# First tile's convolution inputs projected first, weight conversions issued in portions

### What does this kernel compute?

```python
def trunk_layer(x, conv_hist, ssm_state, win_k, win_v, ...):
    proj = jnp.einsum('bld,de->ble', x, w_in)          # columns: z | x,B,C | dt | q | k | v
    z, xbc, dt_raw, q, k, v = jnp.split(proj, in_proj_split_points(), axis=-1)
    xbc_hist = jnp.concatenate([conv_hist.astype(xbc.dtype), xbc], axis=1)
    conv = conv_b
    for i in range(CONV_W):                            # 4 taps, causal
        conv = conv + conv_w[i] * xbc_hist[:, i:i + seq]
    xbc = jax.nn.silu(conv)
    xs, bm, cm = jnp.split(xbc.astype(f32), [...], axis=-1)
    dt = jax.nn.softplus(dt_raw.astype(f32) + dt_bias.astype(f32))
    y, new_ssm = ssd_scan(xs, dt, a, bm, cm, ssm_state.astype(f32))
    y = gated_rms_norm(y + d_skip[:, None] * xs, z, ssm_norm_w)
    o = band_attention(q, k, v, slopes, attn_sinks)    # prompt: window of 128 keys and own chunk
    # sample stream: window_step_attention over the cached keys and its own
    mix = jnp.einsum('ble,ed->bld', jnp.concatenate([y, o], axis=-1), w_out)
    h = layer_norm(DEEPNORM_ALPHA * x + mix, ln1_g, ln1_b)
    ff = jnp.einsum('blf,fd->bld', jax.nn.silu(h @ w_gate) * (h @ w_up), w_down)
    y = layer_norm(DEEPNORM_ALPHA * h + ff, ln2_g, ln2_b)
    return y, new_conv, new_ssm, new_k, new_v
```

### What was edited?

For tile 1 (with the sample stream, tile 0) the four x pieces are loaded and projected first, in the order of `FIRST`, and each pair of their columns is convolved right after it; then come k, v, dt, q and z. The stage `ini`, which transposes the sample stream's cached keys and state, moves from the start to behind dt and signals a semaphore of its own. GpSimd no longer issues all 34 conversions in a row: ten are issued, then the loads of tile 2's first six ring buffers (`load_again`), then twelve more; the twelve of the down pieces are issued at the `gu` stages of tile 1. SyncE's loads begin six pieces later for that, and the load of the normalization's rows (`cf[:, L1G:]`, 2 MB) moves to the place ahead of piece 13 of tile 1. The parts left out below give `ini`'s semaphore its name, pick buffers by count, and replace a wait of the same kind on VectorE.

```diff
--- before
+++ after
@@ -21,6 +21,7 @@
 NPC, RING = 43, 6
 P_Z, P_Q, P_KV, P_X, P_G, P_D = 0, 2, 4, 5, 9, 31
+FIRST = (5, 6, 7, 8, 4, 2, 3, 0, 1)
 def interleave(main, side, first=0):
...
@@ -277,18 +278,33 @@
         def projections(t):
             out = [("kvh", t, 0)]
-            tiles = [0, 1] if t == 1 else [t]
-            for st, n in (("z", 2), ("q", 2), ("k", 1), ("v", 1), ("kvo", 1), ("hal", 1), ("x", 4)):
+            for st, n in (("z", 2), ("q", 2), ("k", 1), ("v", 1), ("dt", 1), ("kvo", 1), ("hal", 1), ("x", 4)):
+                if st != "kvo" or t == LAST:
+                    out += [(st, t, i) for i in range(n)]
+            return out
+
+        def first_projections():
+
+            out = [("kvh", 1, 0), ("hal", 0, 0), ("hal", 1, 0)]
+            before_ = []
+            for i in range(4):
+                out += [("x", 0, i), ("x", 1, i)]
+                for u in (0, 1):
+                    for c in (2 * i, 2 * i + 1):
+                        out += [("cv", u, c)] + [("cs",) + p for p in before_]
+                        before_ = [(u, c)]
+            out += [("halo", 0, 0), ("halo", 1, 0)] + [("cs",) + p for p in before_]
+            for st, n in (("k", 1), ("v", 1), ("dt", 1), ("kvo", 1), ("q", 2), ("z", 2)):
                 for i in range(n):
-                    out += [(st, u, i) for u in tiles if st != "kvo" or u in (0, LAST)]
-                if st == "v":
-                    out.append(("dt", t, 0))
+                    out += [(st, u, i) for u in (0, 1) if (st, u) not in (("kvo", 1), ("dt", 0))]
+                if st == "dt":
+                    out.append(("ini", 0, 0))
             return out
         def norm2(t):
             return [(t, b) for b in range(4)] + ([(0, 0)] if t == 1 else [])
-        ORDER = [("xb", 0, 0), ("xb", 1, 0), ("ini", 0, 0), ("xt", 0, 0)] + [("xt", 1, c) for c in range(4)]
+        ORDER = [("xb", 0, 0), ("xb", 1, 0), ("xt", 0, 0)] + [("xt", 1, c) for c in range(4)]
         left = []
         for t in range(1, NT + 1):
             side = list(left)
@@ -301,13 +317,13 @@
                 if t == 2:
                     side += [("hts", 0, 0), ("ha", 0, 0)]
                 side += [("ha", t - 1, 0)]
-            proj = projections(t) if t < NT else []
+            proj = first_projections() if t == 1 else projections(t) if t < NT else []
             ORDER += interleave(proj, side, 1) if proj else side
             conv = []
-            for u in ([0, 1] if t == 1 else [t] if t < NT else []):
+            if 1 < t < NT:
                 for c in range(9):
-                    conv += [("cv", u, c)] if c < 8 else [("halo", u, 0)]
-                    conv += [("cs", u, c - 1)] if c else []
+                    conv += [("cv", t, c)] if c < 8 else [("halo", t, 0)]
+                    conv += [("cs", t, c - 1)] if c else []
             gu = [("gu", t - 1, i) for i in range(11)] if t > 1 else []
             ORDER += interleave(gu, conv) if gu else conv
             if t + 1 < NT:
@@ -343,12 +359,12 @@
         LOADS, load_no, slot_sum = [], {}, []
         for it in range(1, NT + 1):
-            for t, ws in ((it, range(P_G)), (it - 1, range(P_G, NPC))):
+            for t, ws in ((it, range(P_G) if it > 1 else FIRST), (it - 1, range(P_G, NPC))):
                 if 1 <= t < NT:
                     for w in ws:
                         n = load_no[(t, w)] = len(LOADS)
                         LOADS.append((t, w))
-                        slot_sum.append((slot_sum[n - RING] if n >= RING else 0) + 16 * (n >= P_G))
+                        slot_sum.append((slot_sum[n - RING] if n >= RING else 0) + 16 * (n >= P_G + RING))
         def group(w):
@@ -359,8 +375,8 @@
         def piece_here(e, t, w):
             n = load_no[(max(t, 1), w)]
-            if n < P_G:
-                e.wait_ge(d_first[w], 16)
+            if n < P_G + RING:
+                e.wait_ge(d_first[w], 16 if n < P_G else 32)
             else:
                 e.wait_ge(d_slot[n % RING], slot_sum[n])
@@ -422,7 +438,7 @@
             def store(w):
                 piece_here(e, 1, w)
-                e.dma_start(out=wscr_v[w], in_=slots[w % RING][:]).then_inc(d_store[w], 16)
+                e.dma_start(out=wscr_v[w], in_=slots[slot_of(1, w)][:]).then_inc(d_store[w], 16)
             def load_x(t):
                 for b in range(4):
@@ -431,13 +447,14 @@
                     r0 = row0(t, b)
                     e.dma_start(out=hb[t % 2][b][:], in_=x_d[r0:r0 + 128, :]).then_inc(d_x[b], 16)
-            for w in range(P_G):
+            for w in FIRST:
                 store(w)
             e.dma_start(out=hbS[0:64, :], in_=xs_d[:, :]).then_inc(d_xs, 16)
             load_x(1)
-            e.dma_start(out=cf[:, L1G:], in_=cf_d[:, L1G:]).then_inc(d_rows, 16)
-            for n in range(P_G, len(LOADS)):
+            for n in range(P_G + RING, len(LOADS)):
                 t, w = LOADS[n]
+                if (t, w) == (1, P_G + 4):
+                    e.dma_start(out=cf[:, L1G:], in_=cf_d[:, L1G:]).then_inc(d_rows, 16)
                 if w == P_D and t + 1 < NT:
                     load_x(t + 1)
                 load(n)
@@ -480,6 +497,14 @@
                     e.wait_ge(d_store[LOADS[n - RING][1]], 16)
                 e.dma_start(out=slots[n % RING][:].rearrange("p k c -> p (k c)"), in_=wp_d[w]).then_inc(d_first[w], 16)
+            def load_again(n):
+
+                w, old = LOADS[n][1], LOADS[n - RING][1]
+                e.wait_ge(*used(1, old))
+                e.wait_ge(d_store[old], 16)
+                e.wait_ge(d_store[w], 16)
+                e.dma_start(out=slots[n % RING][:], in_=wscr_v[w]).then_inc(d_first[w], 16)
+
             def load_rows(t):
                 for b in range(4):
                     r0 = row0(t, b)
@@ -491,23 +516,30 @@
                 if st == "xb":
                     if t == 0:
                         e.dma_start(out=xb_s[0:64, :], in_=xs_d[:, :]).then_inc(d_xbs, 16)
-                        load_cast(0)
+                        load_cast(FIRST[0])
                     else:
                         if t > 2:
                             e.wait_ge(pe_gu, 4 * no("gu", t - 2, 10))
                         if t != 2:
                             load_rows(t)
                         if t == 1:
-                            for w in range(1, RING):
+                            for w in FIRST[1:RING]:
                                 load_cast(w)
                             e.dma_start(out=wdt[:].rearrange("p k c -> p (k c)"), in_=w_dt_d[:, :]).then_inc(d_wdt, 16)
-                            for w in range(RING, P_G):
+                            for w in FIRST[RING:]:
                                 load_cast(w)
                             e.dma_start(out=wout[:].rearrange("p k c -> p (k c)"), in_=w_out_d[:, :]).then_inc(d_wout, 16)
                             e.wait_ge(pe_xt, no("xt", 1, 3))
                             load_rows(2)
-                            for w in range(P_G, NPC):
+                            for w in range(P_G, P_G + 10):
                                 convert(w)
+                            for n in range(P_G, P_G + RING):
+                                load_again(n)
+                            for w in range(P_G + 10, P_D):
+                                convert(w)
+                elif st == "gu" and t == 1:
+                    for w in range(P_D + i, P_D + i + 1) if i < 10 else range(P_D + 10, NPC):
+                        convert(w)
                 elif st == "kvo":
                     e.wait_ge(act_kvo, no("kvo", t))
                     if t == 0:
@@ -601,14 +633,14 @@
                 elif st == "ini":
                     e.wait_ge(d_ini, 48)
                     e.wait_ge(d_cf, 16)
-                    pt = bank(two(("ini", 0), 2))
+                    pt = bank(two(("ini", 0), 2, True))
                     e.transpose(pt[:, 0:128], kvtok[:, 0:128], ident_f).then_inc(pe_ini, 1)
-                    pt = bank(two(("ini", 1), 2))
+                    pt = bank(two(("ini", 1), 2, True))
                     for c in range(4):
                         m = e.transpose(pt[:, cols(c)], sbuf_s[:, cols(c)], ident_f)
                     m.then_inc(pe_ini, 1)
                 elif st == "z":
-                    if i == 0:
+                    if i == 0 and t > 1:
                         for c in range(nb):
                             e.wait_ge(*EV[("xt", t, c)])
                     piece_here(e, t, P_Z + i)
@@ -622,6 +654,9 @@
                         m.then_inc(pe_z if b + 2 >= nb else pe_zh, 1)
                 elif st in ("q", "x"):
                     w = (P_Q if st == "q" else P_X) + i
+                    if st == "x" and i == 0 and t < 2:
+                        for c in range(nb):
+                            e.wait_ge(*EV[("xt", t, c)])
                     piece_here(e, t, w)
                     sl = slots[slot_of(t, w)]
                     for cc in range(2):
@@ -675,7 +710,7 @@
```

(27 more changed lines are left out.)

### What did one profiled run look like?

The page is one execution under the profiler, slowest core; times in us unless marked ns, Lnnn a source line. Parts: engine busy times, 40 slices in busy tenths (PEclk is TensorE's granted clock), DMA queues, the critical chain, the costliest instruction groups (busy, mean ns, idle before and its releaser), DMA issues.

```text
span 1839.3 us, 31979 instructions; the slowest of 8 cores (1833.2 to 1839.3 us)
## 1 busy us (share of the span) xinstructions
PE 1584.0 (86%) x11048; PEld 960.6 (52%) x11048; DVE 947.7 (52%) x1502; ACT 596.6 (32%) x937; POOL 489.1 (27%) x517
## 2 busy tenths in 40 slices
PE   5546469989999999989998899999998999987991
PEld 4323335567545664466545654566446654564470
DVE  1467116474475746475556637574647545573111
ACT  2334212342433442333323342334233333333101
POOL 2301005000560127001810154013700181016305
PEclk9868779999999999999999999999999999998996
DMA  9999994632557235633554355723562255323431
GB/s 195 196 124 147 125 173 128 177 75 67 172 167 187 62 120 174 200 84 96 173 185 113 86 158 167 186 67 115 172 195 81 94 170 162 121 73 125 155 111 46
DMA packets 68373, 249.40 MB, mean 136 GB/s; under 512 B 8310, under 2 KB 8566, under 8 KB 67484
## 3 DMA queue, kind: packets, MB, share of 16 engines
q1 hardware_dynamic: 55232, 196.86, 35.5%
q0 software_dynamic: 12688, 49.96, 16.3%
q10 hardware_dynamic: 300, 0.55, 0.1%
HBM read 257.49 MB, written 39.87 MB: 162 GB/s over the span
## 4 chain that ended last, share of the span: by engine, by line
PE 79%; DVE 10%; issue 5%; another core or an unknown queue 2%; POOL 2%; DMA 1%; ACT 1%; DVEq 0%; POOLq 0%; ACTq 0%
PE bank L801 33%; PE bank L830 14%; PE bank L630 10%; PE bank L771 6%; PE bank L620 3%; PE bank L780 1%; DVE sb_F L1111 1%; DVE sb_gn L1223 1%; DVE sb_l_st L1046 1%; DMA sb_hT<-x 1%; PE bank L599 1%; PE bank L690 1%; DVE sb_F L1187 1%; PE bank L642 1%
## 5 line engine op out<-in xcount | busy, mean ns | idle before, releaser
L801 PE MATMUL bank<-sb_hT,sb_slot 128*128 128x512 bf16 x2816 | 612.6, 380 | 10.6 <-DVE sb_hT L1254 10.6
L801 PEld LDWEIGHTS bank<-sb_hT,sb_slot 128*128 128x128 bf16 x2816 | 274.8, 98 | 341.9 <-issue 14.7
L830 PE MATMUL bank<-sb_slot,sb_act 128*128 128x256 bf16 x2816 | 334.3, 277 | 12.1 <-DVE sb_act L1274 10.2
L830 PEld LDWEIGHTS bank<-sb_slot,sb_act 128*128 128x128 bf16 x2816 | 275.8, 99 | 58.1 <-issue 19.3
L1274 DVE TENSOR_TENSOR sb_act<-sb_sgf,bank 128x512 bf16<-128x512 f32 x176 | 118.8, 684 | 284.9 <-PE bank L801 278.7
L1012 ACT ACTIVATE sb_sgf<-bank 128x512 f32<-128x512 f32 x176 | 105.1, 597 | 416.6 <-PE bank L801 384.3
L1111 DVE SCALAR_TENSOR_TENSOR sb_F<-sb_pre,sb_cf,sb_F 128x512 f32<-128x512 bf16 x192 | 226.7, 1184 | 18.7 <-ACT sb_F L919 5.3
L630 PE MATMUL bank<-sb_xT,sb_slot 128*128 128x512 bf16 x768 | 177.3, 386 | 13.0 <-DMA sb_slot<-wscr 13.0
L471 POOL TENSOR_TENSOR sb_hb<-sb_hb,sb_cf 128x1024 f32<-128x1024 f32 x64 | 159.5, 2492 | 6.5 <-ACT sb_hb L1023 5.9
L473 POOL TENSOR_TENSOR sb_hb<-sb_hb,sb_cf 128x1024 f32<-128x1024 f32 x64 | 157.2, 2456 | 9.5 <-POOL sb_hb L471 0.4
L524 POOL TENSOR_SCALAR sb_rms<-sb_rss 128x2 f32<-128x2 f32 x33 | 6.3, 191 | 566.3 <-ACT sb_gn L984 566.3
(11 more groups left out here) (209 smaller groups left out, 1763.6 us busy)
## 6 DMA issues: line engine op xcount, KB each, us to landing
sb_slot<-wscr SPq DMA_DIRECT2D x303, 512.0 KB, 4.4
sb_hb<-x SPq DMA_DIRECT2D x32, 512.0 KB, 9.0
y<-sb_hb POOLq DMA_DIRECT2D x32, 512.0 KB, 4.2
wscr<-wp POOLq DMA_DIRECT2D x30, 512.0 KB, 120.9
sb_slot<-wscr SPq DMA_DIRECT2D x32, 384.0 KB, 5.3
sb_hT<-x POOLq DMA_DIRECT2D x32, 256.0 KB, 9.0
sb_slot<-wp POOLq DMA_DIRECT2D x9, 512.0 KB, 21.0
wscr<-sb_slot SPq DMA_DIRECT2D x9, 512.0 KB, 11.9
```

What stands on the lines that cost most here:

```text
L801: m = e.matmul(pt, sl[:, kc, cols(jj)], hT[:, kc, :], start=kc == 0, stop=kc == 7)
L830: m = e.matmul(pt[:, 0:256], act_b[:, f, cols(b)], w_, start=f == 0, stop=f == 21)
```

### How long did it take before?

| what | value |
|---|---|
| time, median of 3 runs | 1840.68 us (1840.05 to 1841.87) |
| profiled execution, its own time | 1840.35 us |
| its span, slowest core (7) | 1839.3 us (cores 1833.2 to 1839.3) |
| TensorE busy | 1584.0 us (86%) |
| VectorE busy | 947.7 us (52%) |
| ScalarE, GpSimd busy | 596.6 us (32%), 489.1 us (27%) |
| SyncE's queue (q1) | 196.86 MB, 35.5% of 16 engines' span |
| GpSimd's queue (q0) | 49.96 MB, 16.3% |
| conversions `wscr<-wp` | 30 of 512 KB, 120.9 us from issue to landing, and 4 of 384 KB |

### Did it help?

Change in run time: -0.36%.

The changed kernel took 1835.72 us (median of 6 runs) against 1841.48 us before: ratio 0.9964, 95% interval 0.9949 to 0.9978. The forecast was 1814 us, between 1790 and 1829. Each time is the median over all executions of a set, of which a few had a whole die at a lower clock; the ratios leave those out, and without them no median moves by more than 1.7 us. In the executions behind this number, two to four cores of one die had a lower mean granted clock (0.942 to 0.947) than the others (0.954 to 0.959); when the same kernel was run again later that group was absent, and it took 1823.37 us, ratio 0.9895 (0.9875 to 0.9914).

What follows compares the result with a forecast made beforehand. TensorE was taken as the bound, held twice in the first 370 us. Gate matmuls start 59 us earlier, late conversions take back most, down pieces start near 340 instead of 367: gain about 27 us, 1814 us, 8 in 10 between 1790 and 1829.

Steps and rivals of the forecast that it cites:

- The first hold: First tile's mixer waits 34.6 us for all projections; convolutions beside them were to remove 25 us.
- VectorE's 8 us per x piece: First tile's projections: four convolutions of a piece take 8 us on VectorE against 6 us of TensorE, so VectorE paces.
- the sum: The prediction's arithmetic over the first 370 us, from the two holds to a gain of about 27 us.
- The second hold: Second tile's projections wait 34.6 us for weight slots; early loads were to start gate matmuls near 222, 59 us earlier.
- The late conversions starve the gate pieces: First tile's gate stretch: twelve conversions run to about 323 us; pieces arrive every 12.2 us, TensorE wants one per 3.9.
- their issue at 253 us: GpSimd issues the twelve late conversions behind its normalization of tile 1, at about 253 us, lasting 70 us.
- Down matmuls at 340 us, gain 27 us, 1814 us: End of tile 1's gate stretch: down pieces start near 340 instead of 367 us, giving 1814 us.
- The way to slower: Late conversions starve gate and down pieces for 90 us, ending at about 1850 us; slower overall had chance 0.05.
- the 30 us it counts: The starving of gate and down pieces by late conversions that the forecast included, against 90 us in the slower case.

### Why was the prediction wrong?

**The main cause.** The change frees the second tile's weight slots and starts the first tile's gate matmuls about 52 us earlier (near 229 instead of 281 us). It then runs the twelve conversions of the down weights beside them, and these take back about 34 us: with them left out the kernel takes 1789.9 us instead of 1823.4 us. What is left is a gain of about 19 us, and the recorded runs lost 12 of those again (1835.7 us). Two to four cores of one die had a lower clock in them, and the slowest core counts; outside that group no core took more than 1822.3 us. Without those 12 us the time is in the forecast's range, and they are what put the result outside.

**Step by step.**

- *The first hold: 25 us of the 34.6 us in front of the mixer removed.* Mis-sized. The mixer starts at 98.8 to 102.2 us instead of about 107 us, so 5 to 9 us were gained; with the projection order of before put back alone the kernel takes 1831.6 us against 1823.4 us, which makes it 8 us. I took VectorE's 8 us per x piece for the pace, 32 us in all. The x phase lasts from 27 to 74 us instead, 47 us. The x matmuls of tile 1 come every 10.2 to 10.7 us (at 40.67, 51.34 and 61.49 us), because the evictions of the next piece stand on ScalarE behind the SiLUs of the last (11.9 us of waits on ScalarE in that phase). The short waits also have a price that the sum lacked: from 40 to 70 us TensorE was granted 0.77 to 0.84 of full speed, where it was granted 1.00 before. The projections of k, v, dt, q and z then take another 24 us, about as long as before.
- *The second hold: 34.6 us of slot waits removed, first gate matmul at 222 us.* The waits did go. The gate matmuls start at 227 to 231 us on six cores, near the forecast, but that is partly luck: some 17 us less came from the first hold, and about 11 us came from a gain that the sum lacked. Without waits the second tile's projections also run at full clock (2.4 GHz). They take 40 us from first to last on core 0, against 80 us before (core 7), of which some 28 us were waits and 52 us work, at a mean granted clock of 0.76 to 0.82 over the eight cores.
- *The late conversions starve the gate pieces: 118 us from the first gate to the first down matmul.* Right, in mechanism and size. It is 116 to 124 us, 117 us on core 0, and the slot loads share the transfer engines packet for packet with the conversions (594 against 586). With the conversions left out it is 87.6 us. The forecast also had their issue at 253 us nearly right (256 us on core 0), but not why they come so late: GpSimd is idle from 200 us and waits some 30 us for the 2 MB of the normalization's rows, whose load the change moved back.
- *Down matmuls at 340 us, gain 27 us, 1814 us.* This is the step that failed. The sum was worked out from one core's rows; it had no term for a core at a lower clock, and its range had no room for it. On the six ordinary cores the down matmuls start at 345 to 351 us, and their spans are 15 to 22 us shorter. On core 3 they start at 367.2 us and next to nothing is gained. Its TensorE was never granted more than about 0.81 of full speed from 84 to 244 us. It reached the second tile's projections 6 us after core 0 and needed 49 us instead of 40 us for them, without a wait, so it came to the gate matmuls 15 us later. The starved stretch did not absorb the delay, since the rows and the conversions came 17 us later too. When the unaltered kernel was run again without such a group it took 1823.4 us, inside the range. Of the 9 us that then remain of the error, 7 are there at the first gate matmul (229 instead of 222 us).
- *The way to slower, 90 us of starving, which ends at about 1850 us.* By the sum's own terms 60 us more of starving than the 30 us it counts would end at 1874 us. It did not come about: the hold was 42 to 49 us long and about 34 us of it was lost.

**Was the place of the conversions the mistake?** Not shown either way. Ahead of everything is worse: with the twelve issued right behind the others the kernel takes 1833.4 us, 10 us more than the repeated changed kernel, since the slots starve earlier and the gate matmuls start at 264 us. There the transfer engines are busy for 96% or more of 200 to 285 us. In the changed kernel they are busy for only 56 to 75% of 200 to 250 us (by core), and for the first 30 us of that GpSimd waits for the normalization's rows. My estimate from these shares is that 12 to 22 us of transfer time lie unused there, and that a conversion takes about 4.5 us of it (77% of 5.8 us), so three to five of the twelve would fit in. Loading the rows sooner, or issuing some conversions ahead of the normalization, is the obvious next change, and no run tried it.

**Do the two halves add?** No, the new order needs the portions. The new order without the portions gives nothing (ratio 0.9997), since the second tile's projections then only wait longer for slots (41.7 us). The portions without the new order give 11 us, both together 19 us. In the first case the conversions that starve the slots are all issued by about 76 us, whatever TensorE does later, so an earlier TensorE only waits longer. In the second the twelve that starve the gate pieces are issued behind work that moves with TensorE: at 256 to 263 us with the new order, at 264 to 270 us with the old one. The hold moves along, and the 8 us are kept.

**What stays open.** Why cores of one die had the lower clock in one set of executions and not in the other, of the very same kernel. The new first tile alone doesn't bring it about: it also ran without such a group in the kernel without the late conversions and in the kernel with the new order alone. The kernel before showed no such group in its profiled execution, and no run tells whether the change makes it likelier, or whether it belongs to a chip.

### What carries over to other kernels?

When two queues share the transfer engines packet by packet, a bulk conversion beside a stream of weight loads slows the stream, here to about a third of what the matmuls want (a piece per 10.9 to 12.2 us where they want one per 3.9 us). Work out the total time of the transfers up to the last conversion before moving them about, and look for stretches in which the transfer engines are not full, and for what keeps the conversions out of them. A gain ahead of a starved stage is worth nothing when the loads of that stage come at a time of their own, and is kept when they are issued behind work that moves with it, so test such changes together and alone. And where the metric is the slowest of eight cores, read the granted clock of every core in the stretch that was changed, and run the kernel twice, before a difference of half a per cent is put down to the edit.

### What did the runs show of the hardware?

TensorE's granted clock was neither full nor half, but 0.81 over more than 40 us of unbroken matmuls on cores 2 and 3, where the same work took 49.1 us (core 3) against 39.8 us at full clock on core 0, and the median of one 128x512 matmul of the projections was 437 ns against 379 ns. The two cores had this upper limit from about 84 us to about 244 us; it returned to 1.00 while the matmuls went on. In the same stretch cores 0 and 1, of the same die, were granted 1.00 and started their gate matmuls as early as those of the other die. In the repeated run all eight cores worked through it at 1.00. The Trainium skill describes, on the page "TensorE: Matmul & The Clock Gate" in Part 1, a peak-current limiter that takes a whole die to 13/16 of the clock once three of its cores run dense matmuls, and for as long as the load lasts. The level agrees with the 0.81 here; that the whole die is taken, that three busy cores are enough, and that it lasts as long as the load, does not.
